# Matmuls that nobody reads, beside late products and row tiles of a transformer block on eight cores

## What was changed

`keep_busy(times)` runs that many matmuls of the identity (128x128) with X1 (128x512) into PSUM bank 3, which holds nothing that is read afterwards. TensorE calls it with 3 after each of the waits for 22 to 31 finished products of the first table, ahead of the turning of the weights, and with 2 after the quads of the row tiles 16 to 30 of the second table.

```diff
+        IDLE_BANK = 3
...
             pe.wait_ge(base_ready, 1)
             residual(BASE, EXPERT_BANK)
 
+            def keep_busy(times):
+
+                for _ in range(times):
+                    mm(PS[:, IDLE_BANK, :], IDENT, X1[:, :], start=True, stop=True)
+
+            for j in range(TILES - 10, TILES):
+                pe.wait_ge(dots_done, j)
+                keep_busy(3)
             pe.wait_ge(weights_ready, 1)
             turn_strips(WGT, 2 * TILES).then_inc(weights_turned, 1)
...
             for j in range(TILES):
                 quad(("vexp", j), SEL[:, j, :], EXPERT_BANK, False, j == TILES - 1)
+                if TOPK <= j < TILES - 1:
+                    keep_busy(2)
             ln_stats(1)
```

## The program it belongs to

```python
def peer_layer(x, wq, keys1, keys2, u_tab, v_tab):
    ...
    def one_block(args):
        xb, ib, gb = args                 # tokens, chosen experts (8 heads x 16), gates
        ug = jnp.take(u_tab, ib, axis=0)  # rows of the first table
        vg = jnp.take(v_tab, ib, axis=0)  # rows of the second table
        h = jnp.einsum('td,tkd->tk', xb, ug)
        a = (jax.nn.gelu(h.astype(jnp.float32), approximate=False) * gb).astype(xb.dtype)
        return jnp.einsum('tk,tkd->td', a, vg)
    ...
# in the layer:
    f = peer_layer(x, ...)
    e = jax.nn.sigmoid(jnp.einsum('bsd,de->bse', x, ple_gate_w[i])) * jnp.einsum('bsc,cd->bsd', p[i], ple_w[i])
    x = layer_norm(ALPHA * x + f + e, ln2_g[i], ln2_b[i])
```

## The kernel as it stood

| what | before |
|---|---|
| median of 3 runs | 618.96 us |
| the profiled execution | 621.37 us |
| its slowest core's span | 619.6 us (all cores: 613.9 to 619.6 us) |
| TensorE matmuls busy | 377.8 us, 61% |
| VectorE busy | 159.4 us, 26% |
| HBM | 335 GB/s over the span |
| chain that ended last | DMA 68%, PE 23%, DVE 4% |

### Its profile

How to read it: one execution, slowest core, us unless ns; L and a number is a source line. 1 busy time by engine, 2 the same in 40 slices (tenths; PEclk the granted TensorE clock), 3 DMA queues, 4 the chain that set the end, 5 groups by cost and what they waited for, 6 DMA issues and landing times.

```text
span 619.6 us, 5149 instructions; the slowest of 8 cores (613.9 to 619.6 us)
## 1 busy us (share of the span) xinstructions
PE 377.8 (61%) x2202; PEld 146.8 (24%) x2202; DVE 159.4 (26%) x282; ACT 58.7 (9%) x127; POOL 172.2 (28%) x206
## 2 busy tenths in 40 slices
PE   0779999897859985565656666863000100985764
PEld 0423665564503360010011002110000000820000
DVE  3500000000131210000020006596777877100002
ACT  0202100000212213000001002621000000100000
POOL 6111112112111121112112111234793577054000
PEclk9998989899867885557557556686555555576567
DMA  8999999999999999999999999999999999999980
GB/s 222 343 348 344 323 339 342 347 341 343 315 349 351 345 341 322 337 349 346 342 344 324 345 340 343 345 346 324 335 337 349 341 345 319 343 337 345 341 279 39
DMA packets 30062, 203.08 MB, mean 328 GB/s; under 512 B 4624, under 2 KB 5020, under 8 KB 5664
## 3 DMA queue, kind: packets, MB, share of 16 engines
q0 software_dynamic: 28656, 201.77, 95.7%
q10 hardware_dynamic: 1240, 0.73, 0.4%
q1 hardware_dynamic: 144, 0.26, 0.1%
HBM read 207.30 MB, written 0.26 MB: 335 GB/s over the span
## 4 chain that ended last, share of the span: by engine, by line
DMA 68%; PE 23%; DVE 4%; issue 2%; POOL 1%; ACT 1%; POOLq 0%; DVEq 0%
DMA ring<-in_peer_u,experts 14%; DMA ring<-in_peer_v,second_table_rows 10%; DMA ring<-in_gate 7%; DMA ring<-in_pleg 7%; DMA ring<-in_battn 7%; DMA ring<-in_wout 6%; DMA ring<-in_wq 6%; DMA ring<-in_k 6%; PE ps L485 6%; DMA ring<-in_poolq 5%; PE ps L659 3%; PE ps L562 3%; PE ps L788 2%; PE ps L539 2%; PE ps L499 1%
## 5 line engine op out<-in xcount | busy, mean ns | idle before, releaser
L1190 DVE SCALAR_TENSOR_TENSOR ring<-ring,x_rows 128x2048 f32<-128x2048 f32 x32 | 73.2, 2292 | 22.1 <-DMA ring<-in_peer_u,experts 22.1
L485 PE MATMUL ps<-ring,probs 128*32 128x512 f32 x256 | 52.0, 908 | 28.7 <-DMA ring<-in_wq 14.9
L562 PE MATMUL ps<-x_t,ring 128*128 128x256 f32 x256 | 60.6, 397 | 9.5 <-DMA ring<-in_k 9.5
L459 POOL DMA_INDIRECT ring<-in_peer_u,experts x32 | 49.4, 1543 | 50.7 <-PE ps L485 26.5
L468 POOL DMA_INDIRECT ring<-in_peer_v,second_table_rows x32 | 49.6, 1550 | 46.6 <-PE ps L485 26.6
L485 PE MATMUL ps<-ring,x_t 128*32 128x512 f32 x256 | 48.7, 873 | 21.7 <-DMA ring<-in_peer_v,second_table_rows 19.0
L562 PEld LDWEIGHTS ps<-x_t,ring 128*128 128x128 f32 x256 | 50.4, 200 | 22.7 <-DMA ring<-in_k 14.1
L485 PE MATMUL ps<-ring,own_t 128*32 128x512 f32 x256 | 40.7, 737 | 9.7 <-DMA ring<-in_gate 9.7
L716 PE MATMUL ps<-probs,consts 128*128 128x512 f32 x2 | 2.1, 1142 | 61.0 <-DVE probs L1176 61.0
L485 PE MATMUL ps<-ring,k_t 128*32 128x512 f32 x128 | 26.6, 931 | 17.1 <-DMA ring<-in_wout 17.1
L434 POOL DMA_DIRECT2D ring<-in_gate x32 | 17.0, 530 | 65.8 <-PE ps L562 27.2
(11 more groups left out here) (215 smaller groups left out, 378.4 us busy)
## 6 DMA issues: line engine op xcount, KB each, us to landing
ring<-in_gate POOLq DMA_DIRECT2D x32, 1024.0 KB, 41.4
ring<-in_poolq POOLq DMA_DIRECT2D x16, 1024.0 KB, 31.7
ring<-in_wout POOLq DMA_DIRECT2D x16, 1024.0 KB, 44.0
ring<-in_wq POOLq DMA_DIRECT2D x16, 1024.0 KB, 44.7
ring<-in_pleg POOLq DMA_DIRECT2D x16, 1024.0 KB, 44.4
ring<-in_k POOLq DMA_DIRECT2D x8, 1024.0 KB, 39.2
ring<-in_bpool POOLq DMA_DIRECT2D x8, 1024.0 KB, 37.9
ring<-in_v POOLq DMA_DIRECT2D x8, 1024.0 KB, 43.8
```

What stands on the lines that cost most here:

```text
L459: pool.indirect_dma_start(RING[:, n % SLOTS, :], None, a["peer_u"], bass.IndirectOffsetOnAxis(ap=IDS[:, j // TOPK, j % TOPK:j % TOPK + 1], ...
L485: r = mm(PS[n * T:(n + 1) * T, bank, :], stationary, RING[:, s, n * QW:(n + 1) * QW], start=start, stop=stop, skip_group_check=True)
L562: r = mm(PS[:, K_BANKS + h // 2, (h % 2) * S:(h % 2 + 1) * S], RING[:, slot_of(unit), c:c + VD], XT[:, k, :], start=(k == 0 and h % 2 == 0 ...
L1190: v.scalar_tensor_tensor(out=u, in0=u, scalar=1.0, in1=XREP, op0=ALU.mult, op1=ALU.mult, accum_out=H[:, j:j + 1]).then_inc(dots_done, 1)
```

## Measured

Run time went up by 1.8%.

The kernel after takes 630.6 us (median of 4 runs, 629.9 to 631.6) against 619.18 us before (4 runs): a ratio of 1.0185, with a 95% interval of 1.016 to 1.021, or 11.4 us. The prediction was 625 us in a range of 620 to 633.

The account below looks back on a forecast made before the run. Transfers, not TensorE, were taken to bound the kernel where the change acts. Fifteen 2.8 us steps against 2.56 of arrival add 3.6 us, the half-clock start some 2.5: +6 us, so 625 us, range 620 to 633.

Parts of the forecast that it names:

- they lie on the path: Matmuls beside the row tiles: tile and pair take 2.8 us at best against 2.56 of arrival, giving +6 us in all.
- the delay add up to the last tile: Fifteen tile-and-pair steps from 572.65 end at 614.7, the last tile at 615.7 instead of 612.1: +3.6 us.
- the step: Row tile and pair on TensorE: 1.0 + 1.8 = 2.8 us at best, the pair's 1.8 estimated from 2.22 at clock 0.81.
- The start: The first one or two tile-and-pair steps, at the clock 0.50 that rules there, add some 2.5 us.
- The 6 us: Total predicted loss at the end: +3.6 us from fifteen steps and some 2.5 us from the first one or two.
- they shorten the 13.8 us of selection matmuls to about 7: Selection from 527.96: matmuls beside the dots start from an idle engine and keep it awake, so 13.8 us become about 7.
- change nothing at the end: Faster selection gains nothing: tiles 0 to 14 are already coming, the queue never runs dry, TensorE catches up by about tile 11.
- pair and tile fit the gaps: Row tiles: engine awake at full clock, last arrivals still set the end, 619.5 us; within half a per cent given 0.21.
- the clock falls to 0.81 under the steady load: Row tiles with pairs: a step would cost 3.45 us and the end move by some 15 us; no separate chance given.

## Afterwards

### Why the prediction was right in its cause and too small in its size

**The cause.** The kernel is slower because two unread matmuls beside each late row tile of the second table make TensorE slower than the transfers that it had been waiting for. Quad and pair take 1.00 + 1.91 = 2.91 us at full clock; the rows come every 2.56 us (38.4 us for 15 tiles on the slowest core before). After, no quad behind tile 16 waits for rows, and TensorE works for some 15 us when the transfers are over. With the pairs alone, without the matmuls beside the products, the kernel took 631.8 us against 622.2 for the kernel before measured beside it; with the matmuls beside the products alone it took 621.6, no change. With one matmul instead of two a step is 2.05 us, below 2.56, and the kernel took 623.1 against 622.2: no measurable loss. The prediction had said that it is the pairs, that they lie on the path, and that the rest of the change does not.

**Position, not number.** The prediction let the delay add up to the last tile. With pairs beside the seven tiles 16 to 22 alone the kernel took 622.15 us, the same as before (622.2): on the slowest core TensorE worked off the next three tiles in 2.78 us, and waited again. With seven beside tiles 24 to 30 it took 629.6 us. A delay costs what is left of it when the last rows have landed.

**The size.** The prediction was +6 us, to 625; measured are +11.4, to 630.6. The sum along TensorE itself was nearly right: 45.6 us from tile 16's quad to the end of the last (15 steps of 2.8, 2.5 for the start at half clock, and the last quad of 1.06), where the slowest core took 46.3. Within it the step was mis-sized, 2.91 instead of 2.8, which makes 1.65 us over fifteen steps; the estimate had scaled a 2.22 us pair by the clock from 0.81 to 1.00, which gives 1.8, and the pair took 1.91. The start cost 1.6 us instead of 2.5. Together that is only 0.7 us.

The step that failed is the one behind it: what those 45.6 us were held against. The 6 us are what they exceed the 39.5 us of a single core by, the slowest of the profiled execution before. That core was the slowest because its tile 16 came late (572.65 us, on the others 567.72 to 571.22) and its last rows too: over the cores the stretch was 35.9 to 39.7 us long, 38.1 in the mean. After, it is some 46 us on every core (44.7 to 47.1), whatever its last rows do. So the mean core loses 8.0 us here and not 6.1; of the difference 1.3 are the choice of the core, the rest the sum. The runs bear out that size: the pairs alone cost 9.6 us (631.8 against 622.2), and 9.1 us in the span of a core, as the mean of all cores and runs (626.7 against 617.6). A core that is the slowest for its own late rows understates what a new limit costs.

What else separates +6 from +11.4 is not traced to a cause. The two profiled executions lie 8.5 us apart on their slowest cores (619.6 and 628.1): 6.9 in this stretch, 1.9 because tile 16 starts at 574.52 instead of 572.65, less 0.2 behind the last quad. But tile 16 stands ahead of the first pair, and four of the other runs, which change nothing of the kernel after up to there, put the latest tile 16 of their profiled executions anywhere from 575.69 to 577.69 us, so that 1.9 us may be scatter. The other 2.9 us are where the profiled executions stand: 621.37 is 2.2 above the median before (619.18), 629.9 is 0.7 below the one after.

**The matmuls beside the products.** By the prediction they shorten the 13.8 us of selection matmuls to about 7, and change nothing at the end. The second held (621.6 us with them alone against 622.2, a ratio of 0.9989, 0.997 to 1.0009), the first did not: the selection took 12.35 us on the slowest core. The clock stood at 1.00 when it began, and at 0.50 in the window from 535 to 540 us, with TensorE busy for all of it. The step that failed is that an engine awake at the start stays awake.

**The two other ways.** The prediction weighed two more. That pair and tile fit the gaps did not happen, with 2.91 against 2.56 us; one matmul a tile, with 2.05, did fit. That the clock falls to 0.81 under the steady load, for a loss of some 15 us, did not happen either: it was 1.00 on all eight cores from 580 to 612 us, with TensorE busy in all of that time.

### What to carry to other kernels

Work put into an engine's idle gaps is free only while engine time per step stays below the pace of the arrivals, and work beyond that is free only if enough lighter steps follow to catch up before the last arrival; compare the step with the pace, and look at what stands behind the last filler. When a change makes another engine the limit, work out on every core what it loses, from where the new limit begins there, and not on the slowest core alone; and see how far one execution lies from the median before a shift read from it is added to that median. Waking TensorE's clock ahead of a stretch of small matmuls need not hold through that stretch: read the granted clock inside it.

### What the runs showed of the hardware that was not expected

With the matmuls beside the products the clock was 1.00 ahead of the selection and fell during its first half. The selection is 32 matmuls, which leave two records each in the profile. With the matmuls beside the products alone (621.6 us against 622.2 before), the windows of core 4 show it, where the selection begins at 528.57 us (length, busy PE, granted clock, DMA share, GB/s):

```profile
500.00:520.00 20.00, 19.33 (x44) 1.00 1.00 340
520.00:528.00 8.00, 6.30 (x21) 1.00 0.97 334
528.00:531.00 3.00, 2.43 (x19) 0.88 0.99 333
531.00:534.00 3.00, 3.00 (x16) 0.50 1.02 360
```

In the last row the engine is busy in 3.00 of 3.00 us and granted half its clock. Where the clock stays up the selection does go faster: in the whole change core 1 did its first 32 records in 3.95 us, for most of which the clock was 1.00, and the other 32 at 0.50 in 7.01. What it gains shows nowhere at the end, as the rows of the tiles behind it are still on their way.

The granted clock of 0.81 that the trace of before shows in a dense stage of the token-mixing half came back in none of the fifteen steps after. Nor does it belong to that stage, where the program is the same before and after and most of TensorE's work is matmuls of data with data. These are the windows of core 0 before, core 2 before and core 2 after (columns as above):

```profile
200.00:204.00 4.00, 4.00 (x24) 1.00 1.02 350
200.00:204.00 4.00, 4.00 (x20) 0.81 1.00 344
200.00:204.00 4.00, 4.00 (x19) 1.00 0.97 348
```

Before, cores 0 and 1 stood at 1.00 there and the other six at 0.81 to 0.83; after, all eight at 1.00, with TensorE busy in 4.00 of 4.00 us each time. A clock read in one execution is not yet the price of the next. The Trainium skill, in "TensorE: Matmul & The Clock Gate", Part 1, says that dense matmuls on three cores of a die take the die to 13/16 of the clock, and that operands of zeros or ones don't. The trace differs from the first: in the stage above one die had two cores at 0.81 and two at 1.00, and in the kernel after all eight cores ran row tiles and pairs without a pause for over 40 us at 1.00. The stationary operand of the pairs is an identity, so nearly all zeros; whether that matters there, no run here shows.
